# Eight slots in place of four for the raw weight units of the first modulation stage

## The edit

Units of the first stage (`base < U_QKV`) take slots by `l % 8`; a load of them waits for the low part eight units back in place of four. Slots 0 to 3 are the ones before, also used by all later stages, which keep waiting four back; slots 4 to 7 are new and lie where `sqj` lay and behind it, in the place that `hL` takes later. `sqj` becomes a view of the second half of `xr`. The start of `w_lo` and the counts derived from it go from 4 to 8 to match, and all places that named the raw buffer take it from a list.

```
+EARLY_RAW = 8
     def __init__(self, base, per, it, l):
         self.n = it * per + (base + l)
-        self.raw = (base + l) % RAW
+        self.early = base < U_QKV
+        self.raw = l % EARLY_RAW if self.early else (base + l) % RAW
...
-        self.turn = it * (per // RAW) + (base + l) // RAW
-
-    raw_free = property(lambda s: s.n + 1)
+        self.turn = it + l // EARLY_RAW if self.early else it * (per // RAW) + (base + l) // RAW - (N_ADA * 8 // RAW - N_ADA)
+
+    raw_free = property(lambda s: s.n + (1 if s.early else 1 + EARLY_RAW - RAW))
...
-    lo_done = property(lambda s: s.n + 5)
+    lo_done = property(lambda s: s.n + EARLY_RAW + 1)
...
-    (xN, xs, cc, sqj), e = region(H0, ("xN", [P, NB, D], F32), ("xs", [NS, D], F32), ("cc", [9, D], F32), ("sqj", [P, D], F32))
+    (xN, xs, cc, *early), e = region(H0, ("xN", [P, NB, D], F32), ("xs", [NS, D], F32), ("cc", [9, D], F32),
+                                     *[(f"raw{i}", [P, UNIT], F32) for i in range(RAW, EARLY_RAW)])
     assert e <= L0
+    raws = [raw[:, i, :] for i in range(RAW)] + early
...
+    sqj = xr[:, KD // 2:, :].rearrange("p k t -> p (k t)")[:, 0:D]
     csig = sqj[0:9, :]
...
-    w_raw = [sem(f"w_raw{i}") for i in range(RAW)]
+    w_raw = [sem(f"w_raw{i}") for i in range(EARLY_RAW)]
...
-        for s, n in ((w_lo, 4), (w_used, 2), ...
+        for s, n in ((w_lo, EARLY_RAW), (w_used, 2), ...
```

More of the change, by code:

```diff
@@ L332, in slab @@
         def slab(u, w, k0, col, k=8, width=P, off=0, free=False):
-            dst = raw[:, u.raw, off * P:(off + k * width // P) * P].rearrange("p (k n) -> p k n", n=width)
+            dst = raws[u.raw][:, off * P:(off + k * width // P) * P].rearrange("p (k n) -> p k n", n=width)
             load(u, dst, w[:, k0:k0 + k, bass.ds(col, width)], free)
@@ L363, in gate_turn @@
                     slab(u, w_pool_br, 0, it * P, k=4, free=True)
-                    sp.dma_start(raw[:, u.raw, 4 * P:6 * P].rearrange("p (k n) -> p k n", n=P),
+                    sp.dma_start(raws[u.raw][:, 4 * P:6 * P].rearrange("p (k n) -> p k n", n=P),
                                  w_attn_br[:, 0:2, bass.ds(it * P, P)]).then_inc(w_attn, 16)
@@ L384, in down @@
                 u = Unit(base, per, it, l0 + l)
-                load(u, raw[:, u.raw, :].rearrange("p (k n) -> p k n", n=256),
+                load(u, raws[u.raw].rearrange("p (k n) -> p k n", n=256),
                      rows[bass.ds(rnd, 1), :, :, l * 256:(l + 1) * 256].rearrange("r p k n -> (r p) k n"))
@@ L569, in hi @@
                 act.wait_ge(w_used, u.spl_free)
-            nc.scalar.copy(first[u.spl] if ada else whi[u.spl], raw[:, u.raw, :]).then_inc(w_hi, 1)
+            nc.scalar.copy(first[u.spl] if ada else whi[u.spl], raws[u.raw]).then_inc(w_hi, 1)
         def lead(base, per, it, l):
@@ L843, in lo @@
             dve.wait_ge(w_hi, u.hi_done)
-            dve.tensor_tensor(wlo[u.spl], raw[:, u.raw, :], whi[u.spl], ALU.subtract).then_inc(w_lo, 1)
+            dve.tensor_tensor(wlo[u.spl], raws[u.raw], whi[u.spl], ALU.subtract).then_inc(w_lo, 1)
         def ada_rest(u):
             dve.wait_ge(w_hi, u.hi_done)
-            step(dve.tensor_tensor(rest[u.spl], raw[:, u.raw, :], first[u.spl], ALU.subtract))
+            step(dve.tensor_tensor(rest[u.spl], raws[u.raw], first[u.spl], ALU.subtract))
             step.settle()
@@ L854, in lead @@
             lo(Unit(base, per, it, l + 2))
-        for s, n in ((w_lo, 4), (w_used, 2), (x_free, 1), (y_free, 1), (mod_tr, 1), (mod_row, 1), (mod_out, 1),
+        for s, n in ((w_lo, EARLY_RAW), (w_used, 2), (x_free, 1), (y_free, 1), (mod_tr, 1), (mod_row, 1), (mod_out, 1),
                      (nat_tr, 2), (qk_out, 2), (nat_out, 2), (o_out, 1), (o_mm, 1), (oT_tr, 1), (c_cp, 1), (ks_used, 2),
```

## What the kernel has to compute

```
mod = (silu(c) @ w_ada + b_ada)            # 9 rows of c; w_ada is 2048 x 12288; six vectors of 2048 per row
h   = rms_norm(x, g0) * (1 + mod[1]) + mod[0]
q, k, v, p, B, C, h_conv, gates = split(h @ w_in)
...  three branches (pooling, convolution, dilated attention), gated, summed, @ w_o
x   = x + mod[2] * rms_norm(mix, g1)
u   = conv3((rms_norm(x, g2) * (1 + mod[4]) + mod[3]) @ w_up)
x   = x + mod[5] * rms_norm((gelu(u_gate) * u_val) @ w_down, g3)
```

## The kernel as it stood

| | us |
|---|---|
| median of three runs | 3321.83 |
| fastest and slowest of them | 3316.87, 3325.02 |
| span of the profiled execution, first to last instruction | 3316.6 |
| PE busy | 3176.4 (96%) |
| DVE busy | 1676.2 (51%) |
| ACT busy | 1053.2 (32%) |

### One profiled run, no edit

One profiled execution on the slowest core, in us unless ns is written; L12 is line 12 of the kernel. 1 busy time (PEld: TensorE's weight loads), 2 busy tenths in 40 slices (PEclk: granted clock), 3 DMA queues, 4 the chain that ended last, 5 costly groups with the idle time before them and its releaser, 6 DMA issues.

```text
span 3316.6 us, 63018 instructions
## 1 busy us (share of the span) xinstructions
PE 3176.4 (96%) x25411; PEld 3001.7 (91%) x25411; DVE 1676.2 (51%) x2418; ACT 1053.2 (32%) x1474; POOL 106.7 (3%) x197
## 2 busy tenths in 40 slices
PE   5789998988999999999989999999999999999998
PEld 2489998977999999999979999999999999999997
DVE  4752244456666666664355444444444444444445
ACT  3632222223333333333244232322223222232223
POOL 1000001010000000000000000000000000000000
PEclk7799999999999999999989999999999999999999
DMA  7664323234555555555322333232333323333233
GB/s 242 221 208 125 112 83 109 73 117 128 172 167 166 159 165 169 158 168 160 89 90 77 91 91 102 85 96 85 96 91 91 96 85 101 91 87 93 88 93 127
DMA packets 521253, 401.92 MB, mean 121 GB/s; under 512 B 15446, under 2 KB 462106, under 8 KB 520244
## 3 DMA queue, kind: packets, MB, share of 16 engines
q1 hardware_dynamic: 509298, 356.77, 36.5%
q0 software_dynamic: 11792, 42.65, 3.7%
HBM read 383.66 MB, written 20.24 MB: 122 GB/s over the span
## 4 chain that ended last, share of the span: by engine, by line
PE 91%; DVE 4%; DMA 2%; issue 2%; ACT 1%; DVEq 0%; ACTq 0%; SPq 0%
PE X L1447 12%; PE X L1448 12%; PE X L1449 12%; PE Y L1447 11%; PE Y L1449 10%; PE Y L1448 10%; PE BA L1497 2%; PE BS L1447 2%; PE BO L1449 2%; PE BS L1448 2%; PE BS L1449 2%; DMA raw<-in_w_ada 2%; PE BO L1447 1%; PE BO L1448 1%; PE BA L1447 1%
## 5 line engine op out<-in xcount | busy, mean ns | idle before, releaser
L1447 PE MATMUL X<-hH,whi 128*128 128x260 f32 x3232 | 936.8, 290 | 15.9 <-DVE hL L1289 7.3
L844 DVE TENSOR_TENSOR wlo<-raw,whi 128x1024 fp32r<-128x1024 f32 x564 | 681.8, 1220 | 522.7 <-ACT whi L570 518.1
L1448 PE MATMUL X<-hL,whi 128*128 128x260 f32 x3232 | 921.1, 285 | 0.0
L1449 PE MATMUL X<-hH,wlo 128*128 128x260 f32 x3232 | 920.0, 285 | 0.0
L570 ACT CAST whi<-raw 128x1024 fp32r<-128x1024 f32 x564 | 578.3, 1047 | 855.0 <-PE X L1449 306.8
L1447 PE MATMUL Y<-hH,whi 128*128 128x260 f32 x2720 | 776.0, 285 | 0.0
L1449 PE MATMUL Y<-hH,wlo 128*128 128x260 f32 x2720 | 767.4, 282 | 0.0
L1448 PE MATMUL Y<-hL,whi 128*128 128x260 f32 x2720 | 767.3, 282 | 0.0
L1447 PEld LDWEIGHTS X<-hH,whi 128*128 128x128 f32 x3232 | 616.2, 191 | 50.7 <-issue 27.8
L1449 PEld LDWEIGHTS X<-hH,wlo 128*128 128x128 f32 x3232 | 617.6, 191 | 0.0
L1448 PEld LDWEIGHTS X<-hL,whi 128*128 128x128 f32 x3232 | 617.2, 191 | 0.0
(11 more groups left out here) (431 smaller groups left out, 4200.3 us busy)
## 6 DMA issues: line engine op xcount, KB each, us to landing
raw<-in_w_ada SPq DMA_DIRECT2D x192, 512.0 KB, 3.8
raw<-in_w_up SPq DMA_DIRECT2D x176, 512.0 KB, 4.2
raw<-in_w_in SPq DMA_DIRECT2D x164, 512.0 KB, 3.9
raw<-in_w_down SPq DMA_DIRECT2D x88, 512.0 KB, 3.6
raw<-in_w_o SPq DMA_DIRECT2D x32, 512.0 KB, 4.3
k_s<-in_cache_kv_w POOLq DMA_DIRECT2D x48, 128.0 KB, 3.7
d_x<-xT POOLq DMA_DIRECT2D x1, 4160.0 KB, 15.4
xR<-d_x POOLq DMA_DIRECT2D x1, 4160.0 KB, 14.8
```

What stands on the lines that cost most here:

```text
L844: dve.tensor_tensor(wlo[u.spl], raw[:, u.raw, :], whi[u.spl], ALU.subtract).then_inc(w_lo, 1)
L1447: pe.matmul(ps, h, xh, start=first, stop=False)
L1448: pe.matmul(ps, h, xl, start=False, stop=False)
L1449: return pe.matmul(ps, l, xh, start=False, stop=last)
```

## A guess before measuring

The prediction took the opening to be bound by w_ada loads turning through four slots, with PE busy behind it. Tile gains of 6.0 + 2.4 + 2.3 + 3.7 + 1.4 + 0.8 + 1.3 = 17.9 us off 3321.83 gave 3304, range 3293 to 3314.

## Measured

The edit saved 0.78% of the run time.

The changed kernel takes 3293.66 us in the median (3291.43 to 3295.99), the kernel before in the same runs 3321.36: a ratio of 0.9922, 95% interval 0.9910 to 0.9934, 27.7 us faster. Forecast were 3304 and a range of 3293 to 3314, with 17.9 us gained. Direction and place were right and the size was two thirds of what came. The profiled executions show a little less than the medians: spans of 3316.6 and 3292.5, 24.1 us apart; 25.4 us are gained up to the last column copy of the stage and 1.3 lost behind it. So the later stages are a plain shift, as far as can be told.

What follows compares the result with a forecast made beforehand.

Steps and rivals of the forecast that it cites:

- rival D: Opening: PE fed without gaps stays fast across tile ends, loads ahead of x gain 7 us; 22 to 26 us, 3297; chance 0.10.
- What bounds the opening: First stage: a slot turns in some 7.6 us, so four slots give a w_ada unit only every 1.9 us.
- Tile 0: First eight w_ada units: column copy at 26.1 us in place of 31.04, 4.9 us sooner.
- Unit 7 is there at 17.8: First eight units: unit 3 lands at 11.4 us, then loads follow at 1.6 us a unit.
- Tile 1: Second eight units, DMA-bound: copy moves with x's start (4.9 us) or unit 13 (7.1 us); 6.0 taken.
- 295 GB/s at a share of 0.90, so 328 at full share: 1.6 us a unit: Opening loads: DMA rate with four in flight, scaled to full share, as the pace of deeper loads.
- Rival A: Opening: the engines are the bound, loads stay at 295 GB/s, 1.78 us a unit; 12 us gained, 3310; chance 0.18.
- Tiles 3 and 5: With all raw units present each takes 12.0 us, including about 0.8 of DVE waiting for buffers; gains 2.3 and 1.4 us.
- Tiles 2, 4, 6, 7: Other tiles of the first stage: gains of 2.4, 3.7, 0.8 and 1.3 us.
- Later stages: From the second stage, units from 64: four slots counted as before, so nothing but a plain shift.
- Rival C: Opening: a queue of eight units starves x, which lands 26 us late; slower, 3330 to 3348; chance 0.04.
- Rival B: Opening: depth gives nothing, as SP's queue works on about four loads at once or landing is mostly fixed; 3322; chance 0.06.

## Review

### Why the prediction was right in direction and too small

The median of 3293.66 lies just inside the range, whose lower end is 3293. That owes something to luck: the sum's own bounds ended at 21.7 us, and 25.4 came; the range held it because it took in rival D and 4 us of scatter.

*What bounds the opening.* Right. A load's turn through too few slots was the bound: depth alone moves the time (nothing with four, 10.6, 21.6 and 25.4 us with five, six and eight), places alone don't. The rule of the Trainium skill weighed in the first part, a fixed 2.0 us and the bytes over 436 GB/s ("DMA: Bandwidth & Descriptors", "Anatomy of one DMA"), would have had four slots nearly enough. That section fits it to transfers that GpSimd (POOL here) issues, and these loads are SP's. They landed 4.8 us after their issue with four slots, and the pace rose with every slot up to six: the rule, 3.2 us for a unit, doesn't describe them.

*Tile 0*, 4.9 forecast, 3.4 measured. The failed line is "Unit 7 is there at 17.8": it landed at 21.9. The pace of 1.6 us a unit was taken from a stretch without parameters and laid over one with them; the run with later parameters shows their weight, 265 against 399 GB/s.

*Tile 1*, 6.0 forecast for both, 9.9 measured, beyond my bound of 7.1. This is the main term. The failed step is "295 GB/s at a share of 0.90, so 328 at full share: 1.6 us a unit", and with it "unit 13, the last before it". The loads ran at 387 GB/s, 1.35 us a unit, so x met unit 16 and not unit 14. I read the busy share as a gauge of what was left; with four slots it wasn't one. A second step failed with it: that the copy of tile 1 waits for x's traffic or for unit 13, the last before it. All eight units of tile 1 were past x, PE was done at 36.5, and the copy waited for the casts of tile 2's first two units. Rival A rested on the same reading and fell with it.

*Tiles 3 and 5*, 3.7 forecast, 6.7 measured. Here "0.8 where DVE waits for buffers held by the two units that PE does slowly" and the slow end of the turn didn't come: eight low parts took 9.17 us and the tile 10.5. (The terms of that line add up to 11.2 to 12.0, so the 12.0 taken was their top and not, as it says, near the end of 12.4.) The sum lies where rival D put it (22 to 26 us), to which I gave 0.10, but D's mechanism, PE fast across the tile's end, is the smaller part of these two tiles: by the two profiles of the changed kernel the granted clock is worth 0.6 us of the 3 in tile 5, and five deep a tile 3 at 0.99 still takes 13.6. The rest is loads that are there in time. Nor does a stock of loads keep the clock up by itself: it was 1.00 in one profile of that tile and 0.85 in the other.

*Tiles 2, 4, 6, 7*: 8.2 forecast, 8.8 measured; within what one profile can tell.

*Later stages.* Right: shift and no more. Rival C did not show: x was issued 3.4 us sooner, and nothing waited for it at its use. Rival B is out by the runs of five, six and eight.

### What to carry to other kernels

Count a slot's whole turn, from issue over landing and conversion to release, and divide by the slots: the pace falls until the DMA's own is reached, and the slots beyond serve, if at all, where other traffic gets in the way. A busy share below one with few slots gives no ceiling; look for a run with more of them before multiplying. And where a bulk transfer meets a stream of needed ones, moving it into a pause can be worth half as much as all the slots, and comes on top of them; whatever is moved has to be checked against its own due time. Last, look at what the late step really waits for: in tile 1 it was units that it had no need of.

### What the runs showed of the hardware

Loads of 512 KB in pieces of 2 KB on one queue moved 284, 340, 376 and 386 GB/s with four, five, six and eight slots (18 to 27 us). Beside x's loads of 1 MB in pieces of 8 KB, on another queue, the weights got little with four slots and with eight: four deep unit 14 landed at 44.7 us with x issued at 31.8, eight deep units 16 and 17 at 38.2 and 44.2 with x issued at 28.4. Under 1 MB of parameters in small rows took what the DMA moved, parameters included, from about 390 to 267 GB/s for 5 us. SP's wait for free slots was nearly the same, 149 and 137 us, for a stream that held everything up and for one that held up little. And the same 42 products with the same loads took a tile of 10.50 us at a granted clock of 1.00 and of 11.10 at 0.85.
